# Rounding and differencing a gate tile's weights in two half steps

**Profiler page.** How to read it: one execution, slowest core, us unless ns; L and a number is a source line. 1 busy time by engine, 2 the same in 40 slices (tenths; PEclk the granted TensorE clock), 3 DMA queues, 4 the chain that set the end, 5 groups by cost and what they waited for, 6 DMA issues and landing times.

```text
span 1905.2 us, 26704 instructions
## 1 busy us (share of the span) xinstructions
PE 1720.9 (90%) x11258; PEld 1350.2 (71%) x11258; DVE 877.7 (46%) x1374; ACT 654.6 (34%) x978; POOL 143.2 (8%) x88
## 2 busy tenths in 40 slices
PE   9999999999999999899999999999989865666556
PEld 7899888877898899888888998669987321212112
DVE  4533665666535433756777675655674000000001
ACT  2433441655442333531755464643532100000001
POOL 0044100100010244000000020000000000000000
PEclk9999999999999999999999999999999988778779
DMA  6332334677823323335544422102259999999997
GB/s 250 113 110 91 132 114 174 264 306 298 330 106 111 111 89 116 124 114 228 221 180 174 156 92 70 66 23 89 76 237 411 427 428 428 427 427 427 428 428 313
DMA packets 35543, 414.69 MB, mean 218 GB/s; under 512 B 3936, under 2 KB 4192, under 8 KB 4832
## 3 DMA queue, kind: packets, MB, share of 16 engines
q1 hardware_dynamic: 34992, 410.63, 54.9%
q10 hardware_dynamic: 432, 2.36, 0.3%
HBM read 411.93 MB, written 1.05 MB: 217 GB/s over the span
## 4 chain that ended last, share of the span: by engine, by line
PE 69%; DMA 18%; DVE 7%; ACT 4%; issue 1%; another core or an unknown queue 1%; POOL 0%; SPq 0%; DVEq 0%; ACTq 0%
PE ps L209 35%; PE ps L1128 9%; PE ps L763 7%; DMA high<-in_w_e_up_dram 5%; DMA high<-in_w_e_gate_dram 5%; PE ps L1129 4%; PE ps L1575 3%; PE ps L1197 3%; PE ps L1169 3%; DMA low<-in_w_e_up_dram 3%; DMA low<-in_w_e_down_dram 3%; DMA low<-in_w_e_gate_dram 3%; ACT high L203 2%; DVE high L168 2%; DVE rring L168 1%; PE ps L808 1%
## 5 line engine op out<-in xcount | busy, mean ns | idle before, releaser
L209 PE MATMUL ps<-rarena,rring 128*128 128x256 f32 (+1 forms) x2352 | 324.2, 293 | 12.1 <-DVE rring L168 6.9
L209 PEld LDWEIGHTS ps<-rarena,rring 128*128 128x128 f32 x2352 | 296.7, 192 | 25.4 <-DVE rring L168 9.9
L203 ACT ACTIVATE high<-ps 128x256 f32<-128x256 f32 (+2 forms) x188 | 90.9, 484 | 502.8 <-PE ps L1575 192.5
L1128 PE MATMUL ps<-rarena 128*128 128x512 f32 x704 | 250.9, 401 | 0.0
L168 DVE TENSOR_TENSOR rarena<-ring,rarena 128x2048 fp32r<-128x2048 f32 x76 | 169.0, 2223 | 81.1 <-ACT rarena L203 77.0
L209 PE MATMUL ps<-rarena 128*128 128x256 f32 (+1 forms) x1536 | 199.9, 292 | 1.0 <-DVE low L168 1.0
L209 PEld LDWEIGHTS ps<-rarena 128*128 128x128 f32 x1536 | 193.0, 192 | 8.1 <-DVE low L168 2.2
L1129 PE MATMUL ps<-rarena 128*128 128x256 f32 x704 | 197.5, 281 | 0.0
L168 DVE TENSOR_TENSOR high<-high,ps 128x512 f32<-128x512 f32 x52 | 35.8, 688 | 318.8 <-PE ps L1575 268.3
L203 ACT ACTIVATE rarena<-ring 128x2048 fp32r<-128x2048 f32 x76 | 140.5, 1849 | 116.9 <-PE ps L209 66.1
L203 ACT ACTIVATE low<-ps 128x256 f32<-128x256 f32 (+2 forms) x185 | 77.3, 418 | 263.0 <-PE ps L209 127.1
(11 more groups left out here) (211 smaller groups left out, 2037.0 us busy)
## 6 DMA issues: line engine op xcount, KB each, us to landing
ring<-in_w_in_dram SPq DMA_DIRECT2D x68, 1024.0 KB, 4.9
ring<-in_w_ffn_up_dram SPq DMA_DIRECT2D x22, 2048.0 KB, 8.9
high<-in_w_e_gate_dram SPq DMA_DIRECT2D x18, 2048.0 KB, 48.6
high<-in_w_e_up_dram SPq DMA_DIRECT2D x18, 2048.0 KB, 49.7
high<-in_w_e_down_dram SPq DMA_DIRECT2D x18, 2048.0 KB, 50.2
ring<-in_w_mod_dram SPq DMA_DIRECT2D x12, 2048.0 KB, 8.0
ring<-in_w_e_up_dram SPq DMA_DIRECT2D x9, 2048.0 KB, 50.7
ring<-in_w_e_down_dram SPq DMA_DIRECT2D x9, 2048.0 KB, 50.1
```

The costliest lines, as they stand in the source:

```text
L203: return self.e.activation(out, x, f, scale=scale, **kw)
L209: ins = self.e.matmul(out, l, r, start=first and i == 0, stop=end and i == n - 1)
L1128: PE.e.matmul(v2(b), fr(wh[:, k, o]), fr(F.hx[:, k]), start=k == 0, stop=False)
```

**Timings so far.**

- median of 3 runs: 1906.61 us
- profiled execution: own time, span: 1907.0 us, 1905.2 us
- TensorE busy: 1720.9 us (90%)
- VectorE busy: 877.7 us (46%)
- ScalarE busy: 654.6 us (34%)
- chain that ended last: PE 69%, DMA 18%, DVE 7%, ACT 4%
- HBM read: 411.93 MB

**Computes.**

```python
qlat_l, kvlat_l, krope_l, xm_l, z_l, gmla_l, gml_l = jnp.split(h_l @ w_in, splits, axis=-1)
y_mla_l = attend(q_l, jnp.concatenate([k_c, k_l], 1), jnp.concatenate([v_c, v_l], 1))
hl = mlstm_bidir(...)                                   # four "cells": 2 directions x 2 pairs of heads
y_ml = jax.nn.sigmoid(z_l) * (hn + ml_skip * x_c)       # mlstm_readout
out_l = (jax.nn.sigmoid(gmla_l) * y_mla_l + jax.nn.sigmoid(gml_l) * y_ml) @ w_out
x = x + g1 * out_l                                      # then the router, and the 16 experts of ec_moe
```

**Patch.** The rounded copy of tile u+2 stays in the second half step of tile u. Its difference moves to the half step after, the first of tile u+1. The first two tiles, ahead of the filler, are prepared as before. Instructions, sizes and semaphores are the same; only VectorE's order differs. Counted over the plan (15 half steps in attention, 3 behind it, 22 in the cells, 4 behind `hn`), the differences of tiles 10, 21 and 23 change their stage: 10 from ahead of the cells into them, 21 from the last half step of the cells to the first behind the scalings of `hn`, and 23 from ahead of the `yT` loop to its chunk 4.

```diff
                     if u + 2 < len(UNITS2):
-                        parts_of_weights2(u + 2)
-                    yield
+                        high_weights2(u + 2)
+                    yield
+                    if u + 2 < len(UNITS2):
+                        low_weights2(u + 2)
                 out(*UNITS2[-1][0:2])
 
-            def parts_of_weights2(u):
+            def high_weights2(u):
                 nm, i, ld, c0, z = UNITS2[u]
                 o = unit_columns(z)
                 V.wait_ge(ld)
                 V.cp(fr(high_weights(ld)[:, :, o]), raw_part(ld)[:, :, o]).then_inc(*V())
+
+            def low_weights2(u):
+                nm, i, ld, c0, z = UNITS2[u]
+                o = unit_columns(z)
                 low_part(low_weights(ld)[:, :, o], raw_part(ld)[:, :, o], high_weights(ld)[:, :, o], f"g2u{u}.lo")
...
-            parts_of_weights2(0)
-            parts_of_weights2(1)
+            for u in range(2):
+                high_weights2(u)
+                low_weights2(u)
```

**After the run.** The kernel now needs 0.51% more time.

The changed kernel takes 1915.76 us (median of 5 runs, 1914.11 to 1919.36), the kernel before 1906.61 us (5 runs). The ratio is 1.0051, 95% interval 1.0038 to 1.0065: slower by about 9 to 10 us. The profiled execution took 1919.36 us with a span of 1917.6 us; it is the slowest of the five, so its span is 12.4 us over that of the kernel before, some 3 us more than the medians differ.

What follows compares the result with a forecast made beforehand. From the first expert to the end, the experts' weights were taken to stream at 427 to 428 GB/s without a gap, so the end moves by what the stream loses: 4.5 us, between 2 and 6, giving 1911 us, range 1906 to 1916.

Steps and rivals of the forecast that it cites:

- Most of the moved work costs nothing: In attention TensorE sets the pace and each difference still comes a whole tile early, so moving it costs nothing.
- Two tiles stop TensorE behind the cells: Behind the cells TensorE waits for the differences of tiles 21 and 23; its gate stretch ends near 1431 instead of 1424.9 us.
- The matmuls of tiles 21 and 23 at 7.38/60 us each: Behind the cells, tile 21's 24 matmuls at 7.38/60 us each start near 1414 and end near 1417 us.
- The cells close 1 to 2 us sooner: In the cells VectorE, on the chain, loses tile 21's difference (1.23 us), so they should close 1 to 2 us sooner.
- Taking 4.5 us, between a stream delay of 2 us and an expert delay of 6 us: Experts' weight stream: fifth load about 2 us later, first slot freed by an expert 6 us later; 4.5 us taken between.
- The strongest way to a time not slower: Cells close 2 us sooner, the stream starts sooner, queued loads cover the late experts: about 1905 us; faster had chance 0.07.

**Why the prediction was too low.**

The prediction was 1911 us, with a range of 1906 to 1916 and 0.40 for slower by over 0.3%, the likeliest case being no difference beyond 0.3%. Measured was 1915.76 us, slower by 0.51%: inside the range, but twice the 4.5 us that were forecast.

The main cause of the slowdown is that the difference of two gate tiles now stands behind work that it used to precede, and TensorE waits for it. With tile 21's difference alone moved behind the scalings of `hn` the kernel took 1908.12 us, with tile 23's alone moved into the `yT` loop 1912.09 us, against 1905.61 us for the kernel before in the same session; with the 19 earlier tiles alone moved it took 1904.43 us, no measurable difference (0.9981 to 1.0002).

**Most of the moved work costs nothing: right.** That is the 1904.43 us. In the changed kernel's profile 4.6 us were lost in the attention part, at a granted clock of 0.92 to 0.96 where the kernel before has 1.00. That looked like a second cause, but the 19 earlier tiles, moved alone, cost no time.

**Two tiles stop TensorE behind the cells: right, as a mechanism.** It waits 7.52 us for tile 21 and 6.67 us for tile 23, and no other wait of the kind is left there.

**The matmuls of tiles 21 and 23 at 7.38/60 us each: too short, and the term of the sum that failed.** That rate gives 2.95 us for a tile's 24; they took 4.48 and 5.09 us, 3.7 us more in all, because the granted clock is 0.50, the lower of its two levels (1.2 GHz), behind each wait. The Trainium skill, "TensorE: Matmul & The Clock Gate", section "What's actually happening", says that an idle TensorE is clocked at half rate; this trace agrees, by those 0.50. The rows of before held the warning: there 48 of these matmuls behind two waits took 8.02 us, 0.167 us each. From the scalings of `hn` to the output projection the forecast had 21 us (1410 to 1431) and the profile has 25.0; the clock is 3.7 of the 4.0 that were missing. How much of the measured time the clock costs stays open: with 5.3 us of each wait filled with other matmuls only tile 23 got its speed back, and the kernel took 1.0044 of before against 1.0051, with overlapping intervals.

**The cells close 1 to 2 us sooner: about the right size, but not for the reason given.** The reason was that the difference of tile 21 leaves their end. From the first turning of a tile in the cells to the scalings the kernel before takes 83.5 us. Without tile 21's difference, taken alone, the cells gain only 0.25 us (83.3 us): before, VectorE's last result held ScalarE up by just 0.31 us, and what ScalarE does ahead of the scalings begins when TensorE has finished tile 19. With the 19 earlier tiles alone moved it is 82.7 us, and with all moved and the two waits behind the cells filled in part 82.3 us, so most of the gain comes from the earlier tiles. In the changed kernel's own profile the gain is hidden (84.0 us): a stretch at a lower clock cost about 1.6 us (a group of 12 and one of 8 matmuls at 1386.97 took 2.54 and 2.65 us, before 1.68 and 1.90). This execution also came to the cells 2.35 us later than that of the kernel before, so the scalings start at 1414.06 us and not near 1410.

**Taking 4.5 us, between a stream delay of 2 us and an expert delay of 6 us: wrong as a mechanism, and near its right value by luck.** The 2 us were for the fifth load of the experts' weights, which waits for `yT7`; in the profile it came 9.5 us later (1442.03 against 1432.51). It was not the first gate either: the second half of `w_out` and the ring load behind it wait for tiles 21 and 23 to leave their ring slots, and came 12.2 and 14.3 us later. The 6 us were for the first load into a slot that an expert freed, and the end goes with this one, not with a value between the two. From the output projection to the end of the span it is 478.3 to 478.5 us in all four kernels in which tile 21 or 23 is late, and 480.4 us before; so whatever the projection is late by goes to the end, less about 2 us of slack. The load that shows it was issued at 1470.47 us before, when the stream, read as without a gap, had just begun to run dry (320 and 352 GB/s in two stretches of 4 us), and at 1484.78 us now, after a stretch at 16 GB/s. By that rule the forecast's own 6 us would have been about 4 us, close to the 4.5 us that were taken. So the miss came from the delay of the projection and not from the step to the end: the stretch from the scalings to the projection grew by 11.5 us in the profiles (13.5 to 25.0), which gives about 9.5 us, and the medians differ by 9.15. The profiles are single executions, and a gain of about 1 us in the cells is not in this sum, so it is good to about 1 us only.

**The strongest way to a time not slower,** loads already queued covering the late experts, did not happen: the stream stood nearly still from 1436 to 1440 us (4 GB/s) and from 1480 to 1484 us (16 GB/s).

**What to carry to other kernels.**

A preparation that moves by one step of a plan moves past whatever stands between the steps, so compare the time at which it now ends with the time at which its reader wants it. Inside attention the step put one difference 11 us behind its rounded copy (1281.33 and 1270.31 us; before 1271.64 and 1270.91), and it cost nothing, as TensorE took that tile up only at 1288.03. Behind the cells, where two stages join, the same step put tile 23's difference 8.0 us into the `yT` loop, and TensorE stood still for it. When a stage at the end streams at a constant rate, find the first load that waits for a slot: once the stream has run dry, the end is that load's issue plus a constant, and a further delay of the engine that frees the slot goes to the end in full. Price matmuls behind a new wait at the rate of matmuls behind a wait, not at the packed rate.

**What the runs showed of the hardware beyond what was expected.**

Almost equal waits need not give equal clocks. In the kernel before, TensorE waited 2.13 and 0.46 us ahead of the two groups of 8 short matmuls that turn `hn`, and the 48 matmuls that followed took 8.02 us, with a granted clock of 0.50 between 1416 and 1420 us. With tile 23's difference alone moved it waited 2.15 and 0.46 us there, and the clock fell to 0.50 as well (1420 to 1424 us). With tiles 2 to 20 alone moved it waited 2.26 and 0.46 us, kept a clock of 1.00, and the 48 took 5.87 us. So 2.15 us of a stretch of 13.5 hung on it. Each kernel was profiled once, so whether the kernel or the single execution decides is not shown.
